# The two weights of an expert group in one load: a sparse and dense expert layer on one core

## The chip, the cores and the metric

The kernel runs on one core of a Trainium2 chip. The metric is the device time of one launch in microseconds (us). The core has TensorE (PE, matrix products), VectorE (DVE), ScalarE (ACT), GpSimd (POOL) and SyncE (SP), which run side by side and wait for each other by semaphores; 16 DMA engines carry data between memory (HBM) and the core's own memory (SBUF, 128 partitions).

## The reference, cut to what matters

One decoder layer: an attention mixer, and then a mixture of 16384 = 128 x 128 tiny experts. Each of the 1032 tokens picks 16 experts in each of 8 heads, and takes their rows of `expert_u` and `expert_v` (1024 numbers each):

```python
eidx = i1 * N_KEYS + i2                                   # N_KEYS = 128
g = softmax(best_s)
a = gelu(einsum('nd,nhkd->nhk', hx, expert_u[eidx])) * g
return einsum('nhk,nhkd->nd', a, expert_v[eidx])
```

Everything is float32.

## The kernel before

The change lies in the last stage, `stage_ffn`. Tokens stand in nine tiles (eight of 128, one of 8), and the stage treats them in two ways at the same time.

**The sparse tiles** (0 to 4 and the last) gather rows. POOL (L2528) issues an indirect load per pick: one row of 8 KB, u and v of an expert side by side (`uv`), for each of the 128 tokens, 1 MB in all, into `ff_rows`. Two such loads are a batch; the ring has places for five batches. DVE forms the dot product with u (L2624), ACT gelu and gate (L2706, L2709), and DVE adds the weighted v (L2590, `sums`). A place comes free, and POOL may issue the gather that is to fill it, when `sums` of its batch is done.

**The dense tiles** (5, 6, 7; 384 tokens) are computed against all experts, a group of 128 experts at a time, for `e` = 0 to 127 (an "expert" below is such a group). PE forms scores S(e) from the transposed u (L2944, 8 matrix products of 128 x 384), ACT takes the gelu (L2807), DVE multiplies by the gates (L2665, called ad(e) below), and PE adds Y(e) = a v (L2958, 6 products of 128 x 512). PE's order is S(e+1), Y(e), S(e+2), Y(e+1) and so on.

SP issues the loads of the dense part: u(e) and v(e), 512 KB each with 4 KB for a partition, into four places each of the tile `ff_room`; and for each two experts the gates, in two halves of 192 KB that consist of runs of 512 bytes, into two places. The semaphore `s_mm` counts finished S, `y_mm` finished Y, `d_a` finished ad. Where SP's queue stands still at a wait, all that is behind it waits too.

What couples both parts is DVE's queue, in program order: three batches go with two experts (`dense_at`). From one even expert to the next DVE runs ad(e), sums; dots, ad(e+1), sums; dots, sums; dots, and then ad(e+2). A late gate or score at ad stops DVE there, and with it the sparse part and POOL's gathers.

Of the kernel before, what the change touches and what calls it, by code (L numbers as in the profile page):

```python
# [25 lines left out]
P = 128  # L26
D = 1024
# [21 lines left out]
PH, NK, TOPK = 8, 128, 16  # L49
# [2254 lines left out]
def stage_ffn(c):  # L2304


    nc, IN, OUT = c.nc, c.IN, c.OUT
# [57 lines left out]
    with ExitStack() as ctx:  # L2365
# [18 lines left out]
        part = lambda at, n: room[:, at:at + n]  # L2384
        w = [part(i * D, D).rearrange("p (k e) -> p k e", e=P) for i in range(2)]
# [4 lines left out]
        sc2 = part(5 * D + 4 * CL, len(LATE) * NK).rearrange("p (n e) -> p n e", e=NK)  # L2390
        second = ring[:, FEW * G:FEW * G + 4].rearrange("p r f -> p (r f)")
        stage = [t.rearrange("p (a n) -> p a n", n=GBLK) for t in (second, part(0, NK * GBLK))]
        u = [part(i * D, D).rearrange("p (k e) -> p k e", e=P) for i in range(4)]
        v = [part((4 + i) * D, D) for i in range(4)]
        hot1 = [c.h2[:, r, 0:4 * NK].rearrange("p (q e) -> p q e", e=NK) for r in range(RQ)]
        hot2 = [c.h2[:, RQ + r, 0:4 * NK].rearrange("p (q e) -> p q e", e=NK) for r in range(RQ)]
        pick_last = c.spare[:, DB * G * P + D:DB * G * P + D + P]
# [7 lines left out]
        hd = c.h2[:, :, D0:D0 + ND]  # L2405
        rows_in = [c.sem(f"ff_rows_in{i}") for i in range(RS)]
        w_in = [c.sem(f"ff_w_in{i}") for i in range(2)]
        u_in, v_in = ([c.sem(f"ff_{t}_in{i}") for i in range(4)] for t in "uv")
        h_out = [c.sem(f"ff_h_out{i}") for i in range(2)]
        g_part = [c.sem(f"ff_g_part{i}") for i in range(8)]  # L2410
        g_in, g_out = ([c.sem(f"ff_{t}{i}") for i in range(2)] for t in ("g_in", "g_out"))
        x_in, stored = ([c.sem(f"ff_{t}{i}") for i in range(6)] for t in ("x_in", "stored"))
        s = {n: c.sem("ff_" + n) for n in ("keys_in q_mm q_copy sc_mm sc_copy top small_in tail_out tail_in "
                                           "h_mm h_copy h_in dot gelu a diag psum accc sum turn half p_mm p_copy hot1 hot2 "
                                           "hot_mm hot_copy s_mm d_gelu d_a y_mm d_out d_turn early hot2_act half_tile").split()}
# [31 lines left out]
        with nc.Block() as block:  # L2447
            @block.sync
            def _(sp):
                sp.dma_start(keys, IN["keysT"]).then_inc(s["keys_in"], 16)  # L2450
                sp.dma_start(ownerT[:], IN["ownerT"]).then_inc(s["small_in"], 16)
                for n in range(HP):
                    if n >= 2:
                        sp.wait_ge(s["q_mm"], n - 1)
                    sp.dma_start(w[n % 2], IN["w_pq"][n]).then_inc(w_in[n % 2], 16)
                    if n == 1:
                        for i in range(2, NS):
                            t0, m = TILES[SPARSE[i]]
                            sp.wait_ge(s["h_copy"], i)
                            sp.dma_start(c.dram["h_rows"][t0:t0 + m], transit[i - 2][0:m]).then_inc(h_out[i % 2], 16)  # L2460
                KL = QUADS // BQ - 1
                for k in range(KL):
                    sp.wait_ge(s["hot_copy"], (k + 1) * BQ)
                    sp.dma_start(gates[k].rearrange("p a n -> p (a n)"), stage[k % 2].rearrange("p a n -> p (a n)"))\
                      .then_inc(g_out[k % 2], 16)
                sp.wait_ge(s["hot_copy"], QUADS)
                for i in range(8):
                    cut = slice(i * NK // 8, (i + 1) * NK // 8)
                    sp.dma_start(gates[KL, :, cut], stage[KL % 2][:, cut]).then_inc(g_part[i], 16)
                sp.wait_ge(g_out[0], 16 * ((KL + 1) // 2))  # L2470
                sp.wait_ge(g_out[1], 16 * (KL // 2))

                def load_u(e):
                    if e < 4:
                        sp.wait_ge(g_part[e], 16)
                    else:
                        sp.wait_ge(s["s_mm"], e - 3)
                    sp.dma_start(u[e % 4], IN["uT"][e]).then_inc(u_in[e % 4], 16)

                load_u(0)  # L2480
                load_u(1)
                for e in range(NK):
                    if e + 2 < NK:
                        load_u(e + 2)
                    if e % 2 == 0:
                        f = e // 2
                        if f >= 2:
                            sp.wait_ge(s["d_a"], e - 2)
                        sp.wait_ge(g_part[e * 8 // NK], 16)
                        for half in range(2):  # L2490
                            src = gates[half * GB:(half + 1) * GB, :, e:e + 2].rearrange("b p a n -> p b a n")
                            sp.dma_start(g2[f % 2][:, half], src).then_inc(g_in[f % 2], 16)
                    if e < 4:
                        sp.wait_ge(g_part[4 + e], 16)
                    else:
                        sp.wait_ge(s["y_mm"], e - 3)
                    sp.dma_start(v[e % 4], IN["v"][e]).then_inc(v_in[e % 4], 16)
                    if e == TAIL_OUT:
                        sp.wait_ge(pk.done, len(ORDER))
                        sp.dma_start(c.dram["tail_pick"], pk.expert[TAIL % 2][0:NSA]).then_inc(s["tail_out"], 16)  # L2500
                        sp.dma_start(c.dram["tail_gate"], pk.gate[TAIL % 2][0:NSA]).then_inc(s["tail_out"], 16)
                    if e == TAIL_BACK:
                        sp.wait_ge(s["tail_out"], 32)
                        for dst, src in ((pick_t, "tail_pick"), (gate_t, "tail_gate")):
                            sp.dma_start(dst[:], c.dram[src].rearrange("t (s g) -> (t s) g", g=TAILB * G))\
                                .then_inc(s["tail_in"], 16)
# [316 lines left out]
            def _(pe):  # L2823
# [85 lines left out]
                for B, (i, b) in enumerate(batches[0:BP]):  # L2909
                    hp, part = divmod(B, LATE_PER)  # L2910
# [26 lines left out]
                        hots(q)  # L2937

                def dense_scores(e):
                    pe.wait_ge(u_in[e % 4], 16 * (e // 4 + 1))  # L2940
                    if e:
                        pe.wait_ge(s["d_gelu"], e)
                    for k in range(KD):
                        ins = pe.matmul(SD[:, 0:ND], u[e % 4][:, k, :], hd[:, k, :], start=(k == 0), stop=(k == KD - 1))  # L2944
                    ins.then_inc(s["s_mm"], 1)

                pe.wait_ge(s["hot_copy"], QUADS)
                dense_scores(0)
                for e in range(NK):
                    if e + 1 < NK:  # L2950
                        dense_scores(e + 1)
                    pe.wait_ge(v_in[e % 4], 16 * (e // 4 + 1))
                    pe.wait_ge(s["d_a"], e + 1)
                    if e == 0:
                        pe.wait_ge(s["accc"], ON_PE)
                    for j in range(len(DENSE)):
                        for half in range(2):
                            ins = pe.matmul(Y[j][:, half], ad[e % 2][:, j * P:(j + 1) * P], v[e % 4][:, half_rows[half]],  # L2958
                                            start=(e == 0), stop=(e == NK - 1))
                    ins.then_inc(s["y_mm"], 1)  # L2960
                    if e in TURNS:
                        n = TURNS.index(e) + 1
                        turn_out(n, SPARSE[n])
# [8 lines left out]
def build_program(nc, IN, OUT, upto=99, dbg=None):  # L2972
    with ExitStack() as ctx:
# [91 lines left out]
        c.top_of = lambda t: (own[:, 0, t], own[:, 1, t].bitcast(U32)) if t < EARLY else (top[:, t - EARLY], topi[:, t - EARLY])  # L3065
        c.end_stage()
        stage_ffn(c)


# [28 lines left out]
def lay_out(x):  # L3098
    a = {k: np.asarray(v) for k, v in x.items()}
    w = {k: a[k][0] for k in a if a[k].shape[:1] == (1,) and k not in ("x_prompt", "c_prompt")}  # L3100
    col = lambda v: v.reshape(-1, P).T
    fm = lambda t: np.ascontiguousarray(t.T.reshape(KD, P, -1).transpose(1, 0, 2))
    out = {}
# [22 lines left out]
    out["w_pq"] = feature_tiles(w["w_pq"], P)  # L3126
    out["keysT"] = np.ascontiguousarray(w["sub_keys"].transpose(3, 0, 1, 2).reshape(P, 2 * PH, NK))
    u = w["expert_u"].reshape(NK, NK, KD, P)
    out["uT"] = np.ascontiguousarray(u.transpose(0, 3, 2, 1))
    out["v"] = w["expert_v"].reshape(NK, NK, D)  # L3130
    out["uv"] = np.concatenate([w["expert_u"], w["expert_v"]], 1)
    at = np.arange(P) // (P // NSA) == np.arange(NSA)[:, None]
    out["owner"], out["ownerT"] = at.astype(np.float32), at.T.astype(np.float32)
# [13 lines left out]
    q, k = np.arange(P)[:, None], np.arange(P)[None]  # L3147
    causal = np.where(k <= q, 0, NEG)
    prev = np.where(k >= q, 0, NEG)
    pair = np.where((k <= q) & (k % 2 == q % 2), 0, NEG)  # L3150
# [24 lines left out]
```

## Time and profile before

| | |
|---|---|
| median of 3 runs | 4144.62 us (4136.46 to 4145.33) |
| profiled execution: span from the first to the last instruction | 4156.9 us (0.3% over the median; nothing else of its time is recorded) |
| PE busy | 3734.1 us, 90% |
| DVE busy | 2761.3 us, 66% |
| dense part, S(0) to the last Y | about 2680 to 4110 us of the span |
| bytes moved | 1029.86 MB, of them 726.74 MB by POOL's gathers |

"Busy" is the time in which an engine had an instruction at work. The DMA shares are of 16 engines; q0 is the queue of POOL's gathers, q1 that of SP's loads. "Landing" is the time from a load's issue until its last byte is there.

### The profile page before, as it was taken

To read this page: it belongs to the slowest core of one execution; us is meant where nothing else is said; L and a number is where in the kernel's file an instruction comes from. 1 tells how busy PE (TensorE), PEld (TensorE's weight loads), DVE (VectorE), ACT (ScalarE), POOL (GpSimd) and SP (SyncE) were. 2 spreads that over 40 slices of the span, in tenths; PEclk is the share of its full clock that TensorE was granted. 3 is DMA by queue.
4 is the path that set the end of the run, shared out by engine and by line. 5 is a ranking of instruction groups with operands and counts; after the bars stand their busy time and mean duration, and the time that the engine had idled before them with its cause. 6 is when DMAs were issued, how large, how long until landed. Compare 5 with 4: busy or idle time off the path is not lost.

```text
span 4156.9 us, 43318 instructions
## 1 busy us (share of the span) xinstructions
PE 3734.1 (90%) x14246; PEld 2472.0 (59%) x14246; DVE 2761.3 (66%) x6595; ACT 1273.8 (31%) x3289; POOL 897.8 (22%) x737
## 2 busy tenths in 40 slices
PE   8898989998998899997998777799999999999896
PEld 6576357888986887884454455345444544445443
DVE  2764553352454458876989998567687667967867
ACT  1565442332233323533222577311111111111111
POOL 0000000100001002422222222334333333333332
PEclk8989989797698899999999899999999999999997
DMA  4000110403313435877887678999999999999997
GB/s 166 7 1 31 42 41 6 143 28 125 112 51 118 162 132 195 327 281 295 314 314 293 257 302 336 386 408 408 409 387 400 407 409 375 404 400 411 380 359 286
DMA packets 263501, 1029.86 MB, mean 248 GB/s; under 512 B 28874, under 2 KB 106082, under 8 KB 178290
## 3 DMA queue, kind: packets, MB, share of 16 engines
q0 software_dynamic: 102720, 726.74, 44.4%
q1 hardware_dynamic: 140834, 290.68, 19.1%
q10 hardware_dynamic: 19728, 9.70, 0.8%
q8 instruction: 115, 1.88, 0.2%
q14 instruction: 104, 0.85, 0.1%
HBM read 979.92 MB, written 47.12 MB: 247 GB/s over the span
## 4 chain that ended last, share of the span: by engine, by line
PE 23%; DMA 15%; DVE 12%; issue 2%; ACT 2%; POOL 0%; SPq 0%; DVEq 0%; ACTq 0%; POOLq 0%
DMA ff_room<-in_v 11%; PE banks L2958 9%; PE banks L2944 8%; DVE ff_rows L2624 3%; PE banks L2933 3%; DMA ff_rows<-in_uv,pk_expert 2%; PE banks L2881 2%; DMA mx_x<-gates_dram 2%; DVE mx_x L2650 1%; DVE pk_eq L2265 1%; DVE o_mla_tops L2270 1%; DVE region L2590 1%; DVE ff_acc L2590 1%; DVE pk_eq L2268 1%; PE banks L2832 0%
## 5 line engine op out<-in xcount | busy, mean ns | idle before, releaser
L2958 PE MATMUL banks<-ff_room,mx_x 128*128 128x512 f32 x1536 | 704.8, 610 | 58.7 <-DMA ff_room<-in_v 42.8
L2624 DVE CUSTOM_DVE_ANT_0 ff_rows<-ff_rows,ff_h_row 128x1024 f32<-128x1024 f32 x588 | 696.8, 1221 | 76.3 <-DMA ff_rows<-in_uv,pk_expert 50.4
L2944 PE MATMUL banks<-mx_x,ff_room 128*128 128x384 f32 x2048 | 684.1, 487 | 12.0 <-ACT mx_x L2807 12.0
L2528 POOL DMA_INDIRECT ff_rows<-in_uv,region x324 | 413.1, 1275 | 819.1 <-DVE region L2590 544.4
L2944 PEld LDWEIGHTS banks<-mx_x,ff_room 128*128 128x128 f32 x2048 | 389.6, 191 | 311.9 <-issue 75.4
L2958 PEld LDWEIGHTS banks<-ff_room,mx_x 128*128 128x128 f32 x1536 | 298.0, 195 | 421.6 <-issue 341.3
L2528 POOL DMA_INDIRECT ff_rows<-in_uv,pk_expert x256 | 316.2, 1235 | 673.5 <-PE banks L2933 323.9
L2933 PE MATMUL banks<-ff_rows,o_mla_tops 128*128 128x512 f32 x664 | 336.3, 655 | 81.9 <-ACT o_mla_tops L2718 81.9
L2590 DVE SCALAR_TENSOR_TENSOR region<-ff_rows,ff_a,region 128x1024 f32<-128x1024 f32 x254 | 326.4, 1285 | 4.6
L2706 ACT ACTIVATE ff_gelu<-ff_dots 128x2 f32<-128x2 f32 x294 | 59.4, 202 | 792.9 <-DVE ff_dots L2624 792.6
L180 PE MATMUL banks<-d_w_high,h_high 128*128 128x512 f32 (+1 forms) x648 | 274.5, 424 | 21.9 <-DVE d_w_low L187 21.0
L2665 DVE TENSOR_TENSOR mx_x<-mx_x 128x384 f32<-128x384 f32 x128 | 71.3, 557 | 321.7 <-DMA mx_x<-gates_dram 196.0
L2933 PEld LDWEIGHTS banks<-ff_rows,o_mla_tops 128*128 128x128 f32 x664 | 133.3, 209 | 246.9 <-issue 145.3
L182 PE MATMUL banks<-d_w_high,h_low 128*128 128x512 f32 (+1 forms) x648 | 264.2, 408 | 0.0
L181 PE MATMUL banks<-d_w_low,h_high 128*128 128x512 f32 (+1 forms) x648 | 264.1, 407 | 0.0
L2807 ACT ACTIVATE mx_x<-banks 128x384 f32<-128x384 f32 x128 | 62.7, 490 | 637.2 <-PE banks L2944 637.1
L758 DVE TENSOR_TENSOR banks<-banks,region 128x128 f32<-128x128 f32 (+1 forms) x160 | 53.5, 334 | 228.1 <-PE banks L668 223.0
L180 PEld LDWEIGHTS banks<-d_w_high,h_high 128*128 128x128 f32 (+1 forms) x648 | 166.4, 257 | 46.5 <-DVE d_w_low L187 10.4
L1843 POOL DMA_INDIRECT mx_rows<-in_uv,region x60 | 100.0, 1667 | 428.8 <-DVE region L2287 263.4
L182 PEld LDWEIGHTS banks<-d_w_high,h_low 128*128 128x128 f32 (+1 forms) x648 | 166.8, 257 | 20.4
L181 PEld LDWEIGHTS banks<-d_w_low,h_high 128*128 128x128 f32 (+1 forms) x648 | 167.7, 259 | 18.3
L2590 DVE SCALAR_TENSOR_TENSOR ff_acc<-ff_rows,ff_a,ff_acc 128x1024 f32<-128x1024 f32 x134 | 172.2, 1285 | 2.6
(492 smaller groups left out, 6304.5 us busy)
## 6 DMA issues: line engine op xcount, KB each, us to landing
ff_room<-in_uT SPq DMA_DIRECT2D x128, 512.0 KB, 16.3
ff_room<-in_v SPq DMA_DIRECT2D x128, 512.0 KB, 23.1
mx_x<-gates_dram SPq DMA_DIRECT2D x128, 192.0 KB, 17.6
d_w<-in_w_dil POOLq DMA_DIRECT2D x9, 2048.0 KB, 8.3
d_w<-in_w_ada POOLq DMA_DIRECT2D x32, 512.0 KB, 4.5
mx_w<-in_w_gate SPq DMA_DIRECT2D x24, 512.0 KB, 6.0
gates_dram<-ff_rows SPq DMA_DIRECT2D x3, 4096.0 KB, 14.8
w_ada<-in_w_ada SPq DMA_DIRECT2D x16, 512.0 KB, 4.6
```

Of the source, the lines that this page charges most:

```text
L180: pe.matmul(out, w[0], x[0], start=start, stop=False)
L181: pe.matmul(out, w[0], x[1], start=False, stop=False)
L182: return pe.matmul(out, w[1], x[0], start=False, stop=stop)
L1843: pool.indirect_dma_start(out=ring[:, r, :], out_offset=None, in_=IN["uv"][:, :], in_offset=bass.IndirectOffsetOnAxis(ap=at, axis=0))\
L2528: pool.indirect_dma_start(out=rows[r][:, :], out_offset=None, in_=IN["uv"][:, :], in_offset=bass.IndirectOffsetOnAxis(ap=at, axis=0))\
L2590: ins = dve.scalar_tensor_tensor(out=y[:], in0=v, scalar=weight, in1=y[:], op0=ALU.mult, op1=ALU.add)
L2624: ins = dve.tensor_tensor_reduce(rows[r][:, 0:D], rows[r][:, 0:D], h_row[i % 2][:], 1.0, 0.0, ALU.mult, ALU.add, dots[:, place[B], j:j + 1])
L2665: dve.tensor_tensor(blocks(ad[e % 2]), blocks(ge[e % 2]), g2[e // 2 % 2][:, :, :, e % 2], ALU.mult)\
L2881: ins = pe.matmul(Q[:, i, 0:CL], w[n % 2][:, k, :], c.h2[:, k, NE + i * CL:NE + (i + 1) * CL], start=(k == 0), stop=(k == KD - 1))
L2933: ins = pe.matmul(A[:, half], diag[:, n % DB, j], rows[r][:, D + half * 512:D + (half + 1) * 512], **ends)
L2944: ins = pe.matmul(SD[:, 0:ND], u[e % 4][:, k, :], hd[:, k, :], start=(k == 0), stop=(k == KD - 1))
L2958: ins = pe.matmul(Y[j][:, half], ad[e % 2][:, j * P:(j + 1) * P], v[e % 4][:, half_rows[half]], start=(e == 0), stop=(e == NK - 1))
```

## The change

u and v of an expert are laid side by side in memory (`uTv`), 8 KB for a partition, and one load of 1 MB brings both into one of four places of 8 KB. PE waits once for the pair (ahead of S) and no longer for v ahead of Y. Since the place also holds v, the load of pair e+2 waits for Y(e-2), where the load of u(e+2) waited for S(e-2). v no longer has an issue of its own. The gates of experts e and e+1 are issued behind pair e+2, as they were behind u(e+2).

```diff
-        u = [part(i * D, D).rearrange("p (k e) -> p k e", e=P) for i in range(4)]
-        v = [part((4 + i) * D, D) for i in range(4)]
+        pair = [part(2 * i * D, 2 * D) for i in range(4)]
+        u = [t[:, 0:D].rearrange("p (k e) -> p k e", e=P) for t in pair]
+        v = [t[:, D:2 * D] for t in pair]
...
-                def load_u(e):
+                def load_pair(e):
                     if e < 4:
-                        sp.wait_ge(g_part[e], 16)
+                        sp.wait_ge(g_part[2 * e], 16)
+                        sp.wait_ge(g_part[2 * e + 1], 16)
                     else:
-                        sp.wait_ge(s["s_mm"], e - 3)
-                    sp.dma_start(u[e % 4], IN["uT"][e]).then_inc(u_in[e % 4], 16)
-
-                load_u(0)
-                load_u(1)
+                        sp.wait_ge(s["y_mm"], e - 3)
+                    sp.dma_start(pair[e % 4], IN["uTv"][e]).then_inc(pair_in[e % 4], 16)
+
+                load_pair(0)
+                load_pair(1)
                 for e in range(NK):
                     if e + 2 < NK:
-                        load_u(e + 2)
+                        load_pair(e + 2)
                     if e % 2 == 0:
                         f = e // 2
                         if f >= 2:
...
                             sp.dma_start(g2[f % 2][:, half], src).then_inc(g_in[f % 2], 16)
-                    if e < 4:
-                        sp.wait_ge(g_part[4 + e], 16)
-                    else:
-                        sp.wait_ge(s["y_mm"], e - 3)
-                    sp.dma_start(v[e % 4], IN["v"][e]).then_inc(v_in[e % 4], 16)
...
                 def dense_scores(e):
-                    pe.wait_ge(u_in[e % 4], 16 * (e // 4 + 1))
+                    pe.wait_ge(pair_in[e % 4], 16 * (e // 4 + 1))
...
                         dense_scores(e + 1)
-                    pe.wait_ge(v_in[e % 4], 16 * (e // 4 + 1))
                     pe.wait_ge(s["d_a"], e + 1)
...
-    out["uT"] = np.ascontiguousarray(u.transpose(0, 3, 2, 1))
-    out["v"] = w["expert_v"].reshape(NK, NK, D)
+    out["uTv"] = np.concatenate([u.transpose(0, 3, 2, 1).reshape(NK, P, D), w["expert_v"].reshape(NK, NK, D)], 2)
```

SP's queue before, for two experts of the dense part (names such as `mp_zcopy` are those of semaphores that this stage uses again, here for the landing of the stored gates):

```order
L2478 DMA ff_room<-in_uT 128x1024 [waits ff_s_mm]
L2492 DMA mx_x<-gates_dram 128x3x128 [waits mp_zcopy,ff_d_a]
L2492 DMA mx_x<-gates_dram 128x3x128
L2497 DMA ff_room<-in_v 128x1024 [waits ff_y_mm]
L2478 DMA ff_room<-in_uT 128x1024 [waits ff_s_mm]
L2497 DMA ff_room<-in_v 128x1024 [waits ff_y_mm]
```

SP's queue now, at the same place:

```order
L2480 DMA ff_room<-in_uTv 128x2048 [waits ff_y_mm] x2
L2494 DMA mx_x<-gates_dram 128x3x128 [waits norm_inv,ff_d_a]
L2494 DMA mx_x<-gates_dram 128x3x128
L2480 DMA ff_room<-in_uTv 128x2048 [waits ff_y_mm] x2
L2494 DMA mx_x<-gates_dram 128x3x128 [waits norm_inv,ff_d_a]
```

Six issues for two experts are now four, and the load in front of the gates (the second of each x2) waits for a Y instead of an S.

PE's queue before, Y(1), S(3) and the start of Y(2) (`norm_root` and `norm_inv` are here the landings of v, `norm_sq` that of u):

```order
L2958 MATMUL banks<-ff_room,mx_x 128x512 [waits ff_d_a,norm_root]
L2958 MATMUL banks<-ff_room,mx_x 128x512 x5
L2944 MATMUL banks<-mx_x,ff_room 128x384 [waits ff_d_gelu,norm_sq]
L2944 MATMUL banks<-mx_x,ff_room 128x384 x7
L2958 MATMUL banks<-ff_room,mx_x 128x512 [waits ff_d_a,norm_inv]
```

PE's queue now, at the same place:

```order
L2954 MATMUL banks<-ff_room,mx_x 128x512 [waits ff_d_a]
L2954 MATMUL banks<-ff_room,mx_x 128x512 x5
L2941 MATMUL banks<-mx_x,ff_room 128x384 [waits ff_d_gelu,norm_sq]
L2941 MATMUL banks<-mx_x,ff_room 128x384 x7
L2954 MATMUL banks<-ff_room,mx_x 128x512 [waits ff_d_a]
```

Nothing has moved on PE; the wait for v is gone, and v comes under the wait of S, one place earlier. DVE, ACT and POOL run the same rows.

## Rows read from the trace of the kernel before

**Rows 1.** The page's first line.

```profile
span 4156.9 us, 43318 instructions
```

**Rows 2.** Busy time by engine, clock, DMA share and GB/s, dense stretch.

```profile
2700.00:3900.00 1200.00, 1144.99 (x3054) 583.18 (x3054) 891.99 (x1372) 165.53 (x601) 439.13 (x334) 0.98 1.01 402
```

**Rows 3.** DMA queues (packets, MB, share) and issues (KB, landing us), 2700 to 3900.

```profile
q0 software_dynamic: 47377, 342.64, 69.6%
q1 hardware_dynamic: 75470, 136.47, 30.6%
...
ff_room<-in_v SPq DMA_DIRECT2D x109, 512.0 KB, 23.5
mx_x<-gates_dram SPq DMA_DIRECT2D x110, 192.0 KB, 17.6
```

**Rows 4.** Waits from 2700 to 3900: us in total, times, longest.

```profile
DVE mx_x L2665 <- DMA mx_x<-gates_dram: 176.3, 28, 13.2
...
PE banks L2958 <- DMA ff_room<-in_v: 41.2, 15, 4.5
...
DVE ff_rows L2624 <- DMA ff_rows<-in_uv,pk_expert: 1.1, 1, 1.1
```

**Rows 5.** Timeline of PE (start, us, instruction, idle before): S, Y, S, Y.

```profile
3182.18 5.32 PE L2944 MATMUL banks<-mx_x,ff_room 128*128 128x384 f32 x16
3187.34 5.31 PE L2958 MATMUL banks<-ff_room,mx_x 128*128 128x512 f32 x12
3192.49 5.32 PE L2944 MATMUL banks<-mx_x,ff_room 128*128 128x384 f32 x16
3202.28 7.86 PE L2958 MATMUL banks<-ff_room,mx_x 128*128 128x512 f32 x12 [4.47 <-DMA ff_room<-in_v]
```

**Rows 6.** Timeline of SP's issues for one even expert.

```profile
3166.91 0.33 SPq L2478 DMA_DIRECT2D ff_room<-in_uT  x1
...
3167.34 0.92 SPq L2492 DMA_DIRECT2D mx_x<-gates_dram  x2
...
3168.31 7.40 SPq L2497 DMA_DIRECT2D ff_room<-in_v  x1
```

**Rows 7.** DMA queues from 3172 to 3182 (gathers beside u and v).

```profile
q0 software_dynamic: 388, 2.81, 67.8%
q1 hardware_dynamic: 387, 1.39, 34.4%
```

**Rows 8.** DMA queues from 3186 to 3196 (gathers beside gates).

```profile
q0 software_dynamic: 531, 3.84, 93.5%
q1 hardware_dynamic: 537, 0.27, 9.2%
```

**Rows 9.** Timeline of DVE: ad(e), sums, and ad(e+2).

```profile
3200.97 0.56 DVE L2665 TENSOR_TENSOR mx_x<-mx_x 128x384 f32<-128x384 f32 x1 [12.97 <-DMA mx_x<-gates_dram]
3201.45 2.60 DVE L2590 SCALAR_TENSOR_TENSOR ff_acc<-ff_rows,ff_a,ff_acc 128x1024 f32<-128x1024 f32 x2
...
3216.35 0.56 DVE L2665 TENSOR_TENSOR mx_x<-mx_x 128x384 f32<-128x384 f32 x1
```

**Rows 10.** Timeline of POOL: first gather of each of three batches.

```profile
3204.32 1.67 POOL L2528 DMA_INDIRECT ff_rows<-in_uv,pk_expert  x1 [15.42 <-DVE ff_acc L2590]
...
3209.59 1.68 POOL L2528 DMA_INDIRECT ff_rows<-in_uv,pk_expert  x1 [1.98 <-DVE ff_acc L2590]
...
3214.42 1.70 POOL L2528 DMA_INDIRECT ff_rows<-in_uv,pk_expert  x1 [1.32 <-DVE ff_acc L2590]
```

**Rows 11.** DMA queues from 3199 to 3206.

```profile
q1 hardware_dynamic: 1411, 2.68, 104.2%
q0 software_dynamic: 6, 0.03, 1.2%
```

**Rows 12.** DMA queues from 3207 to 3208.

```profile
q0 software_dynamic: 7, 0.06, 15.1%
```

**Rows 13.** Loads into and out of the gates' tile, 2700 to 3900.

```profile
DMA to landing us min/median/max: 3.8/18.1/33.2
```

More of the change, by code:

```diff
@@ L2407, in stage_ffn @@
         w_in = [c.sem(f"ff_w_in{i}") for i in range(2)]
-        u_in, v_in = ([c.sem(f"ff_{t}_in{i}") for i in range(4)] for t in "uv")
+        pair_in = [c.sem(f"ff_pair_in{i}") for i in range(4)]
         h_out = [c.sem(f"ff_h_out{i}") for i in range(2)]
```

## The prediction

> **What bounds the kernel now.** I began with the span, 4156.9 us [rows 1], and took 1200 us of the dense part apart, 2700 to 3900. There the DMA share is 1.01, PE is busy 1145 of 1200 us and DVE 892 [rows 2]. SP issued 109 loads of v in this time, so one expert takes 1200 / 109 = 11.01 us. The queues of the gathers and of SP held the engines for 69.6% and 30.6% [rows 3], together 100.2%: what must be moved for one expert keeps all 16 engines busy for 1.002 x 11.01 = 11.03 us. DMA is the bound.
>
> The lack does not show where the bytes are. DVE waited for gathered rows once (1.1 us), but 28 times for gates (176.3 us), and PE 15 times for v (41.2 us) [rows 4]. PE alone would be faster: S from 3182.18 to Y at 3187.34 to S at 3192.49 is 5.16 + 5.15 = 10.31 us for an expert; then a wait of 4.47 us, and the Y after it takes 7.86 instead of 5.31 us [rows 5]. Waits and slow starts are the 0.70 us between 10.31 and 11.01.
>
> Why are SP's loads late? SP issued a pair of gates at 3167.34, behind u, and v behind them, whose issue itself stuck for 7.40 us [rows 6]. Beside u and v the two queues move packets one for one, 388 to 387 in 10 us [rows 7]. The prices: 67.8% of 160 engine-us for 2.81 MB in pieces of 8 KB (343) is 0.316 us each; 34.4% for 1.39 MB in pieces of 4 KB (339) is 0.162. Beside gates it is 531 to 537 [rows 8]; 0.319 us for a gathered piece and 14.7 / 527 = 0.028 for one of 512 bytes. So a gates piece waits its turn behind a piece sixteen times its size. Half a gates load is 384 pieces, 24 for an engine: 24 x 0.347 = 8.3 us while gathers stand ready, 0.7 us when none does. The gates issued at 3167.34 reached ad at 3200.97 [rows 9], 33 us later. Today they can nearly afford it: they are issued when S(e-2) ends and used by Y(e), three S and three Y later, 30.9 us.
>
> **The packets.** Two pieces of 4 KB cost 2 x 0.162 = 0.324 us, one of 8 KB 0.316 to 0.319 [rows 7, 8]. For 128 partitions over 16 engines that is 8 x 0.007 = 0.06 us an expert, 8 us over 128 experts; the third digit of the shares leaves 0 to 16 us. The Trainium skill (Perfetto Trace Analysis, DMA Optimizations) says that gathering small transfers into 4 KB or 8 KB can raise throughput dramatically when DMA is the bound. The rows show 2% from 4 to 8 KB.
>
> **The issues.** SP issues 128 loads less, at 0.33 us when nothing blocks them [rows 6]. SP waits for PE most of the time, so this lies beside other work: nothing; if it were on the path, it would be 42 us, which no row supports.
>
> **The pair's place.** The load of u(e+2) was issued after S(e-2), 4 Y and 3 S = 36 us before S(e+2); v had 4 S and 3 Y, the same. The pair is issued after Y(e-2): 2 S and 2 Y, 20.6 us, remain. In the round of turns it needs 8 x (0.317 + 0.317) = 5.1 us where u and v needed 16 x 0.478 = 7.6. Taken alone, this is bearable: v landed after 23.5 us at the median [rows 3], and with that landing S comes 3 us late and three experts last 23.5 + 10.3, 11.3 us each.
>
> **The gates.** They stand behind that load in SP's queue, and so move with it: issued after Y(e-2) instead of S(e-2), with S, Y and S = 15.5 us left until Y(e) instead of 30.9. Their median landing is 17.6 us [rows 3], so they will be late as a rule, and behind a late gate stand ad, then sums, then POOL's gathers. It closes a ring: gates land, ad 0.56, Y(e) 5.2, issue of pair and gates 1.3, landing L [rows 5, 6, 9]. Two experts then take L + 7.0 us wherever this exceeds PE's 20.6, so from L = 13.6 on.
>
> L can't be read off, because what shares the engines changes. I follow the one event of before that is like it. Let the gates land at 0 (3200.95). DVE had stood still for 12.97 us, so no gathers were left. It runs ad and then sums until 3204.05 [rows 9]. POOL issues gathers at 3.4, 8.6 and 13.5 us, two for each batch [rows 10]. Until 3206 the gather queue moved 6 packets and SP's 1411 [rows 11]; the first new ones come between 3207 and 3208 [rows 12], so at 6.5 us. DVE reaches ad(e+2) at 15.4 (3216.35) and stands there until the next gates land.
>
> Before, SP's backlog filled this gap: 2.68 MB in 7 us [rows 11]. Now the wait for Y allows only one pair to be queued behind the gates, 8 x 0.317 = 2.5 us. Some 4 us of all engines stay empty, in every two experts. Afterwards the engines are full: from 6.5 on gathers, 48 pieces for each engine in three batches; from about 10 on the pair issued behind Y(e), which takes until 16, beside 8 gathered pieces. Only then come the gates, 48 pieces in turns against some 27 gathered ones that are left (12 or 13 went before the pair, 8 beside it). They therefore land when the gathers have run out, and the next round begins with an empty queue again. So a round is the 6.5 us plus all DMA work of two experts but the pair that lay in the gap: 2 x 11.03 - 0.1 - 2.5 = 19.4; 25.9 us, **13.0 us an expert**. PE's two S and two Y with one slow start (20.6 + 2.5 = 23.1) and DVE's 15.4 are shorter, so the ring holds.
>
> The sum: (13.0 - 11.0) x 128 = 256 us. The profiled execution would go from 4156.9 to 4413; it lies 12.3 us over the median of the runs, and against the median of 4144.6 I get **4400 us**, 6% slower. The clock's slow starts are in it (PE waits anyway). The few experts without gathers at the end are counted in full, and DVE's picks between batches, which would lengthen the gap, not at all.
>
> Bounds of the gap: with the old median landing, 17.6 + 7.0 = 24.6 us for two, 12.3 each, +165 us, 4310. With no pair in the gap, 28.4 for two, 14.2 each, +410, 4555. From the fastest to the slowest landing of before, 3.8 and 33.2 us [rows 13], the ring would give PE's 10.31 or 20; the first needs empty queues, and the second more gathers than DVE frees. I take 13.0, nearest to the event that rows 9 to 12 show.
>
> **Rivals.** *Faster: the fuller packets help SP's queue.* It gets half of the bytes in the round of turns instead of a third, and 2.5 us of queue less for an expert. If the gates thereby land within 13.6 us, DMA stays full and the 8 us of packets (0 to 16) are the result: 4129 to 4145, likeliest 4137. For it: u and v are 16 of the 40 turns that SP's loads need for an expert. Against it: the gates' 24 turns remain, and their lead is halved. To pass below 4129 the DMA work itself would have to shrink; PE's bound (10.31, 4055 us) needs 6% less of it. The Trainium skill (DMA: Bandwidth & Descriptors, Anatomy of one DMA) counts some 2 us of fixed cost for a DMA that GpSimd issues. As an estimate by that page, 128 loads less would be 256 us; by the trace, whose engines have no gap in which this could lie, it is nothing.
>
> *No change.* The same with the packets' gain at its lower bound or lost to a few late gates: within 8 us of 4145. It needs the ring to stay below 22 us, L below 15.
>
> *Slower by little: only the pair is late.* If DVE's stops let the gates through early, the pair's 20.6 us decide: 11.3 us an expert by the median landing of v, +37 us, 4180; up to the lower bound of my own case, 4310. Against it: gates are the last in the queue of an even expert, not the pair.
>
> *The row of 8 KB is cut into two pieces* (the change does not do what it says): the pair then needs 16 turns, as u and v do, and 7.6 us instead of 5.1. The round is as long, since the gates end with the gathers anyway: 4400 to 4410; it is no case of its own.
>
> **How the numbers follow.** My own case 0.80, pair alone 0.05, no change 0.06, faster 0.09. 0.2%, 8 us, is about what a measurement of this kernel can tell from no change. So faster 0.09, within 0.06, slower 0.85. The range holds my own case from its lower bound, 4290 with the scatter of the runs, to 4520, most of the way to the upper bound; the other cases, 2 in 10, are left out.
>
> **What the profile after should show.** In 2700 to 3900 some 92 pairs instead of 109 loads; DMA share about 0.85 instead of 1.01. DVE waiting for gates in nearly every two experts, some 10 us each. PE waiting 2 to 4 us before every second Y, for ad instead of for v, and hardly ever before S. No gathers for some microseconds after each landing of gates. I am wrong if gates land within 14 us while DMA stays full, or if PE waits before S for pairs.

## The result and the profile after

The changed kernel takes 4472.73 us (median of 4 runs, 4457.97 to 4485.89); the kernel before, beside it, 4140.54. The ratio is 1.0811 (95% interval 1.0782 to 1.0839): 332 us slower, where 256 were forecast. The profiled execution has a span of 4484.1 us, 327 more than [rows 1].

First the page of the changed kernel: its span, the shares of the chain that ended last, and two kinds of load (name, engine, operation, count, KB each, median us to landing).

```profile
span 4484.1 us, 43067 instructions
...
DMA 24%; PE 16%; DVE 13%; issue 2%; ACT 1%; SPq 1%; POOL 0%; DVEq 0%; ACTq 0%; POOLq 0%
...
ff_room<-in_uTv SPq DMA_DIRECT2D x128, 1024.0 KB, 10.1
mx_x<-gates_dram SPq DMA_DIRECT2D x128, 192.0 KB, 17.4
```

A pair lands in 10.1 us, long before its 20.6 are over; gates land hardly later or earlier than before (17.6 in [rows 3]). What has changed is how long they may take. The same 1200 us as in [rows 2], by windows:

```profile
2700.00:3900.00 1200.00, 997.87 (x2459) 493.97 (x2457) 718.96 (x1109) 136.73 (x484) 355.41 (x262) 0.91 0.84 323
```

The DMA share fell from 1.01 to 0.84 and PE's busy time from 1145 to 998 us. The queues in this stretch (packets, MB, share of 16 engines) and SP's loads in it:

```profile
q0 software_dynamic: 37992, 275.57, 59.2%
q1 hardware_dynamic: 47827, 109.34, 24.2%
...
ff_room<-in_uTv SPq DMA_DIRECT2D x87, 1024.0 KB, 9.9
mx_x<-gates_dram SPq DMA_DIRECT2D x86, 192.0 KB, 17.3
```

87 pairs in 1200 us are 13.79 us an expert, 27.6 for the two experts of a round. Of these 59.2 + 24.2 = 83.4%, 23.0 us, is DMA work, and 4.6 us are empty. Before, a round took 22.0 us, all of it work. The waits (engine, line, releaser: total us, times, longest):

```profile
DVE mx_x L2662 <- DMA mx_x<-gates_dram: 456.1, 38, 15.5
...
PE banks L2954 <- DVE mx_x L2662: 189.8, 42, 9.1
...
PE banks L2941 <- ACT mx_x L2804: 6.8, 3, 5.5
```

In 38 of 43 rounds DVE stands still for gates, 12.0 us each time, and in 42 PE then waits for ad ahead of Y, 4.5 us. No engine waits for a pair. The chain of waits (start, us, what) shows the ring closed, round after round:

```profile
3387.76 17.52 DMA mx_x<-gates_dram
...
3405.31 0.57 DVE mx_x L2662
...
3405.92 8.20 PE banks L2954 x12
...
3414.14 0.35 SPq L2480
...
3414.58 0.38 SPq L2494
...
3415.01 18.16 DMA mx_x<-gates_dram
...
3433.19 0.57 DVE mx_x L2662
...
3433.80 7.92 PE banks L2954 x12
...
3442.62 19.00 DMA mx_x<-gates_dram
```

Gates land, DVE forms ad, PE runs Y, SP issues a pair and the next gates, and these take 18.2 us to land: 27.9 us from 3405.31 to 3433.19. POOL's queue (timeline) and stretches of this round (windows: length, busy time and count of PE, PEld, DVE, ACT and POOL, clock, DMA share, GB/s) show what the engines do meanwhile:

```profile
3408.66 1.68 POOL L2525 DMA_INDIRECT ff_rows<-in_uv,pk_expert  x1 [14.15 <-DVE ff_acc L2587]
```

```profile
3405.30:3407.30 2.00, 1.38 (x2) 0.84 (x3) 1.96 (x3) 0.00 (x0) 0.00 (x0) 0.50 0.61 254
3407.30:3409.30 2.00, 2.00 (x3) 0.68 (x2) 2.00 (x2) 0.00 (x0) 0.64 (x1) 0.50 0.00 0
3409.30:3411.30 2.00, 2.00 (x4) 0.77 (x3) 2.00 (x6) 0.56 (x3) 1.70 (x2) 0.50 0.30 66
...
3411.00:3416.00 5.00, 5.00 (x14) 2.55 (x13) 4.96 (x8) 0.44 (x3) 2.72 (x3) 0.95 0.98 316
...
3422.00:3429.00 7.00, 7.00 (x21) 3.80 (x20) 0.00 (x0) 0.00 (x0) 0.00 (x0) 1.00 1.02 413
```

When the gates land (3405.31), the queue of gathers has run out as well: after 1.2 us of leftovers the 16 engines stand still, until the gathers that POOL issues at 3408.66 arrive, about 5.5 us after the landing. This is the place of [rows 9 to 12], but SP's backlog, which filled it there, is gone. Then two stretches differ: 316 GB/s from 3411 to 3416 and 413 from 3422 to 3429, at the same full share. The queues in the one and in the other:

```profile
q0 software_dynamic: 209, 1.58, 97.6%
...
q0 software_dynamic: 375, 2.69, 92.2%
q1 hardware_dynamic: 373, 0.21, 9.8%
```

In the first, gathers are alone: 1.58 MB are 193 pieces of 8 KB, and 97.6% of 80 engine-us (16 engines for 5 us) gives 0.405 us a piece. Beside gates 2.69 MB are 328 pieces, and 92.2% of 112 engine-us gives 0.315, the price of [rows 8].

Being alone is not what makes them dear. The gather queue from 3411 to 3412, 3412 to 3414 and 3414 to 3416:

```profile
q0 software_dynamic: 32, 0.26, 111.6%
...
q0 software_dynamic: 97, 0.78, 96.0%
...
q0 software_dynamic: 80, 0.54, 92.3%
```

These are 32, 95 and 66 pieces at 0.56, 0.32 and 0.45 us, all of them alone. And in the kernel before, from 3210 to 3217, gathers nearly alone cost 0.322 us (345 pieces):

```profile
q0 software_dynamic: 390, 2.83, 99.2%
q1 hardware_dynamic: 11, 0.03, 1.2%
```

Dear are the first pieces after the empty time, and those of 3414 to 3416, when the first gather's 128 pieces are through and the second's begin. What makes them dear no run shows.

### The profile page after: what moved, and what is told of

The parts are those of the page before. It is cut to its first block, busy times and chain, and to the rows that moved or that the text cites. A ratio compares the mean times of both kernels' runs of the same rounds, so it can differ in the third digit from the quotient of the medians.

```text
span 4484.1 us, 43067 instructions
## 1 busy us (share of the span) xinstructions
PE 3840.4 (86%) x14246; PEld 2505.6 (56%) x14246; DVE 2759.9 (62%) x6595; ACT 1277.8 (28%) x3289; POOL 908.6 (20%) x737
## 3 DMA queue, kind: packets, MB, share of 16 engines
q1 hardware_dynamic: 122402, 290.68, 17.6%
## 4 chain that ended last, share of the span: by engine, by line
DMA 24%; PE 16%; DVE 13%; issue 2%; ACT 1%; SPq 1%; POOL 0%; DVEq 0%; ACTq 0%; POOLq 0%
DMA mx_x<-gates_dram 22%; PE banks L2954 10%; DVE ff_rows L2621 3%; PE banks L2930 3%; DMA ff_rows<-in_uv,pk_expert 2%; PE banks L2878 2%; PE banks L2941 1%; DVE mx_x L2647 1%; DVE pk_eq L2265 1%; DVE o_mla_tops L2270 1%; DVE region L2587 1%; DVE mx_x L2662 1%; SPq L2494 1%; DVE ff_acc L2587 1%; DVE pk_eq L2268 1%
## 5 line engine op out<-in xcount | busy, mean ns | idle before, releaser
L2954 PE MATMUL banks<-ff_room,mx_x 128*128 128x512 f32 x1536 | 807.3, 682 | 272.6 <-DVE mx_x L2662 272.6
L2954 PEld LDWEIGHTS banks<-ff_room,mx_x 128*128 128x128 f32 x1536 | 332.9, 221 | 709.2 <-issue 381.6
## 6 DMA issues: line engine op xcount, KB each, us to landing
ff_room<-in_uTv SPq DMA_DIRECT2D x128, 1024.0 KB, 10.1
```

## The experiments

All are timed beside the kernel before.

| kernel | median, us | ratio to before (95%) |
|---|---|---|
| changed kernel | 4472.73 | 1.0811 (1.0782 to 1.0839) |
| e1, gates early | 4141.26 | 0.9997 (0.9976 to 1.0018) |
| e2, kernel before with gates late | 4233.82 | 1.0232 (1.0198 to 1.0267) |
| e3, pair by two loads | 4468.63 | 1.0797 (1.0758 to 1.0836) |
| e6, sums first | 4508.18 | 1.0878 (1.0841 to 1.0915) |
| e7, gates late, ahead of the pair | 4242.79 | 1.0267 (1.0237 to 1.0298) |
| e9, gates of four experts, late | 4306.43 | 1.0398 (1.0374 to 1.0422) |
| e8, gates of four experts, early | 4107.64 | 0.9923 (0.9904 to 0.9943) |
| e5, e1 with two loads | 4163.06 | 1.0091 (1.0058 to 1.0124) |
| e10, e8 with two loads | 4176.41 | 1.0103 (1.0067 to 1.0139) |

**e1: the pair as it is, the gates early.** The issue of the gates of e and e+1 leaves its place behind pair e+2 and goes ahead of pair e+1, where it waits for nothing but its own place (ad of e-3). In the diff the loop's `e` is the odd expert before them, so they are `load_gates(e + 1)`:

```diff
...
+                load_gates(0)
                 for e in range(NK):
+                    if e % 2 and e + 1 < NK:
+                        load_gates(e + 1)
                     if e + 2 < NK:
                         load_pair(e + 2)
-                    if e % 2 == 0:
-                        ... the same issue of the gates of e
```

> The changed kernel with one thing moved: SP issues the gates of experts e and e+1 one place earlier, ahead of pair e+1 instead of behind pair e+2, so as soon as their place is free (after ad(e-3)), 30.9 us ahead of Y(e) again, as before the change. The loads of 1 MB and their wait for Y stay. Theory (the ring of gates): the loss was the gates' place in SP's queue; DMA share in 2700 to 3900 back at about 1.0, 11.0 to 11.4 us an expert, 4140 to 4200 us. Rival (the pair: one load of 1 MB issued only 20.6 us ahead of its S): nothing is gained, 4440 to 4490 us, and PE waits ahead of S.

The whole loss is gone: 4141 us, and the interval holds 1. The windows and loads of e1 in 2700 to 3900, and its waits:

```profile
2700.00:3900.00 1200.00, 1153.81 (x3091) 591.08 (x3090) 915.98 (x1433) 165.04 (x607) 437.68 (x338) 0.99 1.01 404
```

```profile
ff_room<-in_uTv SPq DMA_DIRECT2D x110, 1024.0 KB, 13.8
mx_x<-gates_dram SPq DMA_DIRECT2D x110, 192.0 KB, 21.6
```

```profile
PE banks L2945 <- DMA ff_room<-in_uTv: 33.3, 12, 4.4
...
DVE mx_x L2666 <- DMA mx_x<-gates_dram: 23.2, 8, 4.1
```

The gates now land even later after their issue (21.6 us), yet DVE waits 23 us for them instead of 456, since they have the time. The pair is issued as late as in the changed kernel and costs 33 us of PE's waits, hardly less than v did in [rows 4] (41). So the pair's own lateness is not the loss; the place of the gates is.

**e2: the kernel before, its gates alone moved.** If the gates' place is the loss, u and v in their old loads should suffer from it as well. Here v is issued ahead of the gates, and the gates wait for Y(e-2). Their block moves behind the load of v(e), and one line comes in:

```diff
...
                         if f >= 2:
                             sp.wait_ge(s["d_a"], e - 2)
+                            sp.wait_ge(s["y_mm"], e - 1)
...
```

> The kernel before, u and v apart with their old waits, and only the gates issued later: behind v(e), and with a wait for Y(e-2), as in the changed kernel. Theory (the ring of gates): slow without any pair, 13.2 to 14 us an expert, 4400 to 4500 us, DVE waiting for gates in nearly every round of two experts. Rival (the pair): as the kernel before, 4130 to 4170 us.

Slower, as the theory wants, but by 96 us instead of 260 or more: the size missed. The loads of e2, and its wait for gates:

```profile
ff_room<-in_v SPq DMA_DIRECT2D x101, 512.0 KB, 18.6
mx_x<-gates_dram SPq DMA_DIRECT2D x100, 192.0 KB, 9.2
```

```profile
DVE mx_x L2666 <- DMA mx_x<-gates_dram: 322.5, 39, 14.0
```

These gates land in 9.2 us, not 17: when they reach the engines no load of 1 MB lies ahead of them. The theory needed a second half: a late issue, and a pair in front that moves the gates' turns to the end of the round. e7 tests that half.

**e3: the pair by two loads at the same place.** S waits for both.

```diff
-                    sp.dma_start(pair[e % 4], IN["uTv"][e]).then_inc(pair_in[e % 4], 16)
+                    sp.dma_start(u[e % 4], IN["uT"][e]).then_inc(pair_in[e % 4], 16)
+                    sp.dma_start(v[e % 4], IN["v"][e]).then_inc(pair_in[e % 4], 16)
...
-                    pe.wait_ge(pair_in[e % 4], 16 * (e // 4 + 1))
+                    pe.wait_ge(pair_in[e % 4], 32 * (e // 4 + 1))
```

> The changed kernel with the pair brought by two loads of 512 KB in pieces of 4 KB from two tensors, into the same place, behind the same wait and ahead of the same S. Theory (the ring of gates): piece size and the count of loads matter little; the pair takes 16 turns instead of 8 but gates end when the gathers run out anyway: 4450 to 4500 us. Rival (pieces of 8 KB, dearer than two of 4 KB when they run beside gathers, or held up as a block): a good part of the loss comes back, 4200 to 4350 us.

As expected: no difference that the intervals (1.0758 to 1.0836 beside 1.0782 to 1.0839) can tell. Nearly the same busy times, and the same landing of the gates, stand in the windows, SP's queue and loads of e3:

```profile
2700.00:3900.00 1200.00, 993.12 (x2457) 491.73 (x2455) 722.42 (x1112) 136.90 (x486) 359.15 (x272) 0.91 0.85 322
```

```profile
q1 hardware_dynamic: 59712, 108.09, 24.5%
...
mx_x<-gates_dram SPq DMA_DIRECT2D x86, 192.0 KB, 17.4
```

One load or two is indifferent where the gates set the round. The Trainium skill (Perfetto Trace Analysis, DMA Optimizations) says that splitting a DMA may let parts start sooner where engines are generally idle; with 15% of the engines idle here, no run shows a gain from it.

**e6: DVE's sums ahead of ad.** One theory was that every microsecond between the landing of gates and the next gathers is paid in full, or repaid if the sums no longer stand behind the gates:

```diff
+                    if B > BP:
+                        sums(B - 1)
                     e = dense_at(B)
...
-                    if B > BP:
-                        sums(B - 1)
```

> The changed kernel with DVE's order turned: sums of the last batch stands ahead of ad(e) instead of behind it. Theory (each round of two experts lasts from the landing of the gates to the first gather after it, and then all DMA work): the first release of a gather's place after the landing comes behind ad, two dots and sums (5.7 us) instead of ad and sums (3.1 us), so the gap grows by 2.6 us a round, 64 x 2.6 = 166 us: 4560 to 4660 us. Rival (the gathers are missing because DVE stands still ahead of sums): a batch more is released before DVE stops, gathers go on during the stop, and the kernel is faster: 4300 to 4420 us.

Slower, so the rival fell, but by 36 us over the changed kernel where about 166 were expected. POOL's first gather after a landing at 3411.36 (timeline), the stretch behind it (windows), and the queues and pairs of the 1200 us:

```profile
3417.02 1.01 POOL L2525 DMA_INDIRECT ff_rows<-in_uv,pk_expert  x1 [15.85 <-DVE ff_acc L2587]
```

```profile
3413.40:3415.40 2.00, 2.00 (x3) 0.68 (x2) 2.00 (x3) 0.68 (x3) 0.00 (x0) 0.50 0.00 0
3415.40:3417.40 2.00, 2.00 (x4) 0.85 (x3) 1.96 (x4) 0.00 (x0) 0.38 (x1) 0.68 0.04 8
```

```profile
q0 software_dynamic: 36669, 266.04, 56.0%
q1 hardware_dynamic: 45828, 105.32, 23.2%
...
ff_room<-in_uTv SPq DMA_DIRECT2D x85, 1024.0 KB, 9.0
```

The first gather is issued 5.7 us after the landing instead of 3.3, and the engines stay empty for longer. A round takes 2400 / 85 = 28.2 us, of which 79.2% or 22.4 is work and 5.9 empty: the gap grew by 1.3 us, but the work shrank by 0.6. That agrees with the dear gathers of the changed kernel: over the 1200 us a gathered piece costs 0.331 us here, 0.338 there and 0.320 in [rows 3]. SP issues the pair some 8.5 us after the landing in both, so gathers that come later have it beside them sooner, and fewer pieces may be dear. That link is argued; no run tried it alone.

**e7: the changed kernel, its gates as late but ahead of the pair.** The gates' block, with the wait for Y(e-2), stands ahead of `load_pair(e + 2)`:

```diff
                 for e in range(NK):
-                    if e + 2 < NK:
-                        load_pair(e + 2)
                     if e % 2 == 0:
...
                             sp.wait_ge(s["d_a"], e - 2)
+                            sp.wait_ge(s["y_mm"], e - 1)
...
+                    if e + 2 < NK:
+                        load_pair(e + 2)
```

> The changed kernel with the gates and the pair exchanged in SP's queue, both still behind the same wait for Y(e-2): first the gates of e and e+1, then pair e+2. Theory (the ring, with turns): SP's loads reach the engines some 11 us after the last landing, when the first batch of gathers is nearly done and the second not there yet; gates then pass at 28 ns a piece, as in the run with the gates late but no pair ahead of them, where they landed after 9.2 us: 4200 to 4280 us. Rival (the wait for Y is the loss, whatever stands ahead): 4430 to 4490 us.

As expected: 4243 us, close to e2. The gates in e7's loads:

```profile
mx_x<-gates_dram SPq DMA_DIRECT2D x100, 192.0 KB, 10.2
```

The same issue after the same Y, and 10.2 us of landing instead of 17.3. So of 332 us some 100 belong to the late issue, and some 230 to the pair that stands ahead of the gates. e7 changes that order alone, and so settles the second half.

**e9 and e8: the gates of four experts in one load.** Runs of 1 KB instead of 512 bytes, half the turns for the same bytes. In both DVE's ad takes two instructions, and some tiles have other places. e9 leaves them at the changed kernel's place, for every fourth expert; e8 has them early, as e1.

```diff
+                def load_gates(e):
+                    f = e // 4
+                    if f >= 2:
+                        sp.wait_ge(s["d_a"], e - 4)
+                    sp.wait_ge(g_part[e * 8 // NK], 16)
+                    for at, n, t in ((0, 4, gA), (4, 2, gB)):
+                        src = gates[at:at + n, :, e:e + 4].rearrange("b p a n -> p b (a n)")
+                        sp.dma_start(t[f % 2], src).then_inc(g_in[f % 2], 16)
...
+                    if e % 4 == 1 and e + 3 < NK:      # e8, ahead of load_pair(e + 2)
+                        load_gates(e + 3)
+                    if e % 4 == 0:                     # e9, behind load_pair(e + 2)
+                        load_gates(e)
```

> The changed kernel with gates of four experts in one load (runs of 1 KB), still behind pair e+2 and its wait for Y(e-2). The ring then closes once in four experts. Theory (a gap without any transfer and dearer pieces after it, once a round): half of the loss remains, 4260 to 4340 us. Rival (each pair late by its wait for Y): as the changed kernel, 4440 to 4490 us.

> Pairs of 1 MB, gates issued early, and gates of four experts in one load with runs of 1 KB: half the turns for the same bytes (DVE multiplies in two instructions, places moved, one of them new). Theory (with gates on time the DMA work is the bound): 192 turns less an expert, at most 0.1 to 0.15 us of 11.03, and fewer waits behind gates: 4115 to 4140 us, 0 to 0.6% below the kernel before. Rival (PE is the bound once nothing is late): 10.4 to 10.6 us an expert, 4060 to 4085 us.

e9 has about half as many waits for gates, and half the loss: 165 of 332 us. Its waits, 22 where the changed kernel has 38:

```profile
DVE mx_x L2667 <- DMA mx_x<-gates_dram: 306.3, 22, 17.8
```

e8 is faster than both kernels, by 0.77% (0.57 to 0.96), a little more than expected. Its loads and waits in 2700 to 3900:

```profile
ff_room<-in_uTv SPq DMA_DIRECT2D x111, 1024.0 KB, 10.2
```

```profile
PE banks L2949 <- DMA ff_room<-in_uTv: 11.2, 11, 2.1
```

With fewer turns in front of it a pair lands in 10.2 us instead of e1's 13.8, and PE's waits for pairs fall from 33 to 11 us. DVE's 23 us of waits for gates are gone too, so how much of the gain is the turns' alone is not shown.

**e5 and e10: e1 and e8 with the pair in two loads.** The edit is that of e3. This prices the merged load where the gates are early.

> The kernel with the gates issued early, its pair brought by two loads of 512 KB in pieces of 4 KB instead of one of 1 MB in pieces of 8 KB; places and waits as they were. What 8 KB runs are worth once nothing is late. Theory (a piece of 8 KB costs 2% less than two of 4 KB): 0.06 us an expert, 4140 to 4155 us, within 0.3% of the run with one load (4141). Rival (eight turns less among the gathers let the loads land earlier, and that carries more than the pieces): 4160 to 4190 us.

> The kernel with gates of four experts in runs of 1 KB, issued early, with its pair brought by two loads of 512 KB in pieces of 4 KB. Theory (pieces of 8 KB are worth 0.06 us an expert): 4108 to 4125 us, the gain over the kernel before stays with the wide gates. Rival (the gain came from the pair): 4130 to 4150 us.

Here my theory (8 us, the price of the pieces) fell, and its rival held for e5: the ratio goes from 0.9997 to 1.0091, by 0.9%, and from e8 to e10 from 0.9923 to 1.0103, by 1.8%, more than any theory said. PE's waits for v, in e5 and in e10:

```profile
PE banks L2946 <- DMA ff_room<-in_v: 54.6, 23, 9.0
```

```profile
PE banks L2950 <- DMA ff_room<-in_v: 68.5, 14, 12.9
```

Two loads need 16 turns of 4 KB for an expert, one needs 8 of 8 KB. v, issued behind u, lands in 17.3 us in e5, where e1's pair needs 13.8, and PE waited for it 23 times in e5 and 14 times in e10 in spite of 20.6 us of lead. In both, S waits for u and v although it reads only u, so a part of this price may be the place of the wait and not the turns; no run separates them. The kernel before has two loads too, but 36 us for them. e1, one load and a short lead, comes out the same as it: one load and less lead cancel.

## Why the prediction was right, and where its sizes were not

**The bound and the ring** held. DMA was full before and has a hole now, which the ring of gates, ad, Y and issue opens in every round; e1 takes the ring away and with it all of the loss.

**The gap** was forecast at 4 us of empty engines for two experts; 4.6 were measured, with the first gathers about 5.5 us after the landing where 6.5 were forecast.

**The round** was forecast as 6.5 us and 19.4 us of work, 25.9 together; it is 27.6. The term that failed is the 19.4: I priced every gathered piece at 0.316 us, while the 193 of the 5 us behind the gap cost 0.405 on average (1.07 us more for each engine), as the first pieces of a gather into empty engines are dear. By totals, the gathers' queue holds the engines for 59.2% of 27.6 = 16.3 us a round where it was 69.6% of 22.0 = 15.3, and SP's for 6.7 in both. Of the missing 1.7 us, 1.1 are this and 0.6 the gap.

**Y in the ring** was mis-sized too. I wrote L + 7.0, with 5.2 us for Y, though [rows 5] showed 7.86 for a Y after a wait. It took 8.20, at a granted clock of 0.50 until 3411 (the 1.2 GHz level) after PE had stood still, so the ring is L + 9.7, and SP issued the pair 8.8 us after the landing, 3.0 later than 0.56 + 5.2 has it. For so long gathers start with nothing beside them; that may be behind a part of the 1.1 us, but no run kept the clock up to show it. The landing L, 18.9 in the forecast round, was 17.5 to 19.0 in the chain.

**The sum.** 1.7 x 64 = 109 us more than forecast; (27.6 - 22.0) x 64 = 358 against the measured 327 of the spans shows 31 fewer at the ends; that fits the experts without gathers, which had been counted in full. What remains, 78, is about the 71 us between the forecast span, 4413, and 4484.1.

**The signs.** 87 pairs (92 forecast), DMA share 0.84 (0.85), waits for gates 12 us each (10), PE 4.5 us ahead of every second Y (2 to 4), nothing for pairs: all there, each a little stronger than forecast.

**The packets** were the other wrong size. 8 us counted only the bytes' price and not the turns. Where the gates are early, one load instead of two is worth 0.9% to 1.8%; with the gates late it is nothing (e3). So the rival "fuller packets help SP's queue" had a true mechanism. It lost to the gates' place, and with the gates early (e1) its gain is used up by the pair's shorter lead. The rival that a row of 8 KB is cut in two is out: e3, whose pieces are of 4 KB, has 59712 packets in SP's queue and the changed kernel 47827, and the difference is about the 87 x 128 that such a cut would add.

**The issues** were rightly put at nothing: e3 issues 128 loads more than the changed kernel and takes no longer.

**The pair's place** was rightly called bearable. "Only the pair is late" gave 4180; e1, which is that case, gave 4141: the pair landed in 13.8 us, not in v's old 23.5.

## What to carry to other kernels

When loads are merged, look at what stands behind them in the same queue: the merged load waits for the later of two places, and what follows inherits that wait. Price the lead of the small load behind it before the bytes of the large one. Where queues share engines packet by packet, count turns: one load in fewer, longer pieces landed in 13.8 us instead of 17.3 (e1, e5), though its bytes cost 2% less at most.

## What the runs showed of the hardware

Gathers of 8 KB cost 0.405 us a piece in the 5 us after an empty time, at 316 GB/s and a DMA share of 0.98, and 0.315 in a full stream beside gates, at 413 GB/s and 1.02. A full share is therefore no proof of full throughput. Nearly alone but in a running stream (before, 3210 to 3217) a piece cost 0.322 us, so the start is dear and not the lack of a second queue.

The two queues moved 375 to 373 packets in the 7 us shown, one for one, though one kind has sixteen times the bytes of the other. In the trace's packet records some 290 of the 327 gathered pieces there begin within 5 ns of the end of a 512-byte packet (by chance it would be about 50), so the turns are of one piece each. The Trainium skill (DMA: Bandwidth & Descriptors, Queues, rings and completion order) says that an engine takes turns between its queues packet by packet, with some 9 to 17 descriptors to a packet as typical. The trace agrees on the turns, but here one run of 512 bytes or one row of 8 KB makes one; the measurement decides. By that rule small runs pay with waiting. e8, which halves their number at equal bytes, is in line with it: 0.77% below the kernel before, with pairs that land in 10.2 us instead of e1's 13.8.
